# Stick-breaking attention as a running product in an eight-core Trainium2 encoder layer

**Profile.** How to read it: one execution, slowest core, us unless ns; L and a number is a source line. 1 busy time by engine, 2 the same in 40 slices (tenths; PEclk the granted TensorE clock), 3 DMA queues, 4 the chain that set the end, 5 groups by cost and what they waited for, 6 DMA issues and landing times.

```text
span 1367.0 us, 17180 instructions; the slowest of 8 cores (1353.8 to 1367.0 us)
## 1 busy us (share of the span) xinstructions
PE 1101.8 (81%) x5165; PEld 465.5 (34%) x5264; DVE 691.8 (51%) x816; ACT 680.4 (50%) x1023; POOL 81.6 (6%) x111
## 2 busy tenths in 40 slices
PE   2696977766777666669949969799999969999993
PEld 1342322222222211224424424344444424444441
DVE  4466667677777787763413429644301073340106
ACT  4435778788889999982212229733301023330102
POOL 0100000000001000000010010001010100101000
PEclk9998999999998898899979989899999989999997
DMA  9800000000006001010060073445445474544503
GB/s 262 162 1 0 1 1 1 1 1 1 1 1 93 1 1 32 1 55 38 1 92 1 1 142 106 78 62 87 69 74 80 67 179 62 82 73 71 84 1 123
DMA packets 55143, 74.81 MB, mean 55 GB/s; under 512 B 3216, under 2 KB 48400, under 8 KB 55056
## 3 DMA queue, kind: packets, MB, share of 16 engines
q0 software_dynamic: 46992, 46.27, 23.0%
q1 hardware_dynamic: 8064, 27.44, 5.7%
HBM read 111.59 MB, written 8.39 MB: 88 GB/s over the span
## 4 chain that ended last, share of the span: by engine, by line
PE 63%; issue 13%; ACT 11%; DVE 9%; DMA 3%; ACTq 0%; DVEq 0%; POOL 0%; SPq 0%; POOLq 0%
PE pp L466 16%; PE pp L481 12%; ACT RX L536 6%; PE pp L316 6%; PE pp L406 4%; PE pp L446 4%; PE pp L411 4%; DVE RX L657 3%; PE pp L355 3%; PE pp L486 2%; PE pp L423 2%; PE pp L418 2%; PE pp L344 2%; PE pp L318 2%; PE pp L361 1%
## 5 line engine op out<-in xcount | busy, mean ns | idle before, releaser
L466 PE MATMUL pp<-R,WS 128*128 128x512 bf16 x1003 | 226.3, 386 | 14.1 <-DVE RX L737 12.3
L525 ACT ACTIVATE RX<-pp 128x1024 f32<-128x1024 f32 (+3 forms) x160 | 142.8, 893 | 72.1 <-PE pp L348 49.4
L481 PE MATMUL pp<-WS,R 128*128 128x512 bf16 x752 | 166.2, 379 | 3.5 <-DVE R L720 2.1
L536 ACT ACTIVATE RX<-RX,ST 128x1024 bf16<-128x1024 f32 (+3 forms) x160 | 161.7, 1010 | 0.2
L720 DVE TENSOR_TENSOR R<-pp,GB 128x512 bf16<-128x512 f32 x128 | 88.4, 692 | 136.4 <-ACT GB L586 136.4
L586 ACT ACTIVATE GB<-pp 128x512 f32<-128x512 f32 x128 | 76.3, 597 | 147.4 <-PE pp L466 142.8
L466 PEld LDWEIGHTS pp<-R,WS 128*128 128x128 bf16 x1024 | 101.2, 99 | 139.1 <-issue 22.5
L531 ACT ACTIVATE RX<-RX 128x1024 bf16<-128x1024 f32 (+3 forms) x160 | 147.4, 921 | 1.4 <-DVE RX L657 1.4
L344 PE MATMUL pp<-R 64*128 64x512 bf16 (+3 forms) x320 | 61.5, 373 | 88.6 <-DVE RX L657 86.9
L355 PE MATMUL pp<-RX,CBF 128*128 128x512 bf16 (+3 forms) x309 | 89.3, 370 | 43.4 <-ACT RX L536 40.4
L657 DVE TENSOR_TENSOR RX<-pp,RX 128x1024 f32<-128x1024 f32 (+2 forms) x80 | 85.2, 1065 | 49.2 <-PE pp L355 42.5
(11 more groups left out here) (111 smaller groups left out, 1144.3 us busy)
## 6 DMA issues: line engine op xcount, KB each, us to landing
WS<-w_up POOLq DMA_DIRECT2D x32, 512.0 KB, 7.4
WS<-w_down POOLq DMA_DIRECT2D x32, 512.0 KB, 6.6
RX<-x SPq DMA_DIRECT2D x26, 512.0 KB, 18.3
out<-RX SPq DMA_DIRECT2D x16, 512.0 KB, 2.8
WS<-w_in POOLq DMA_DIRECT2D x8, 512.0 KB, 13.1
WS<-w_gate POOLq DMA_DIRECT2D x8, 512.0 KB, 8.8
R<-x SPq DMA_DIRECT2D x6, 512.0 KB, 7.0
GB<-gains SPq DMA_DIRECT2D x4, 512.0 KB, 7.5
```

The source lines that it names most:

```text
L466: i = e.matmul(bank(b), wv[:, k, (g // 2) * 128:(g // 2) * 128 + 128], hT[:, half, k, s * 512:(s + 1) * 512], start=k == 0, stop=k == 7)
L481: i = e.matmul(bank(t), AT[:, fc, t * 128:(t + 1) * 128], wv[:, fl, :], start=fc == 0, stop=False)
L525: e.activation(E_[n % 2][:, :, c0:512], z3(n % 2)[:, :, c0:512], AF.Exp).then_inc(e_d, 1)
L536: e.activation(SP_[n % 2][:, :, c0:512], E_[n % 2][:, :, c0:512], AF.Ln, bias=ONEC).then_inc(sp_d, 1)
```

**Timings so far.**

- time, median of 3 runs: 1376.14 us
- the three times: 1374.62, 1376.14, 1529.56 us
- time of the profiled execution: 1368.49 us
- its span, slowest core: 1367.0 us
- spans of the 8 cores: 1353.8 to 1367.0 us
- TensorE matmul busy: 1101.8 us (81%)
- VectorE busy: 691.8 us (51%)
- ScalarE busy: 680.4 us (50%)
- GpSimd busy: 81.6 us (6%)

**Task.**

```python
def stick_breaking_attention(q, k, v):
    """q, k, v: (B, H, S, hd). Strictly causal stick-breaking attention:
    A[t,s] = sigmoid(z_ts) * prod_{s<j<t} (1 - sigmoid(z_tj)), s < t"""
    ...
    z = jnp.einsum('bhqd,bhkd->bhqk', qb, kb).astype(jnp.float32) * scale
    mask = jnp.arange(t1)[None, :] < jnp.arange(t0, t1)[:, None]
    log_1mb = jnp.where(mask, jax.nn.log_sigmoid(-z), 0.0)
    tail = lax.cumsum(log_1mb, axis=3, reverse=True) - log_1mb
    attn = jnp.where(mask, jnp.exp(jax.nn.log_sigmoid(z) + tail), 0.0)
    outs.append(jnp.einsum('bhqk,bhkd->bhqd', attn.astype(vb.dtype), vb))
```

**Patch.** Attention no longer goes through logarithms. With the keys running away from the query, the product of (1 - sigmoid(z)) over the keys passed is a running product r, and the weight of a key is the difference of two neighbours of r. The sequence is reversed on the host, in and out, so that this order is the order of the free axis; the pooling mixer and the order of the projections are turned around with it. A step now has two heads, 128 queries on the partitions and up to 512 keys on the free axis; there are again 160 steps with the same widths. ScalarE writes sigmoid(-z) over the scores in PSUM, VectorE scans each head from there (multiply by the next element, then maximum with a mask) into SBUF, GpSimd subtracts neighbours into bf16, TensorE transposes the weights block by block, ScalarE copies them to SBUF, and TensorE multiplies them with the values in blocks of 128 queries.

```diff
+STEPS = []
+for _p, _s in enumerate(SPANS):
     for _hp in range(4):
-        _kbs = list(range(4 * _j + 3, -1, -1))
-        for _i, _kb in enumerate(_kbs):
-            TILES.append(dict(j=_j, hp=_hp, kb=_kb, c0=max(0, 128 * (_kb - 4 * _j)), first=_i == 0,
-                              last=_i == len(_kbs) - 1, diag=_kb >= 4 * _j, chain=4 * _j + _hp))
-NTL = len(TILES)
-CHAIN_END = [n for n, t in enumerate(TILES) if t["last"]]
+        for _q in range(4):
+            for _c in range(_s, 4):
+                STEPS.append(dict(p=_p, s=_s, hp=_hp, q=_q, c=_c, diag=_c == _s, c0=128 * _q if _c == _s else 0,
+                                  first=_q == 0 and _c == _s, last=_q == 3 and _c == 3, grp=4 * _p + _hp))
+NST = len(STEPS)
...
+        RR = [RX[:, 6144 + i * 1026:7170 + i * 1026].rearrange("p (h n) -> p h n", h=2) for i in range(2)]
+        AA = [RXb[:, 16400 + i * 1024:17424 + i * 1024].rearrange("p (h n) -> p h n", h=2) for i in range(3)]
+        ATS = [RXb[:, 28800 + i * 1024:29824 + i * 1024].rearrange("p (h n) -> p h n", h=2) for i in range(2)]
+        MSK = RX[:, 15424:16064]
         OACC = bank(6)
+
+        def tps(n):
+            return bank(4 + n % 2).bitcast(BF16).rearrange("p (h n) -> p h n", h=2)
 
         def z3(zb):
             return PP[zb][:].rearrange("p (h n) -> p h n", h=2)
...
+            for n in range(NST):
+                t = STEPS[n]
+                r, c0 = RR[n % 2], t["c0"]
+                e.wait_ge(rc_d, n + 1)
+                e.wait_ge(sc_d, 2 * n + 2)
+                if n >= 3:
+                    e.wait_ge(tr_d, n - 2)
+                e.tensor_tensor(out=AA[n % 3][:, :, c0:512], in0=r[:, :, c0:512], in1=r[:, :, c0 + 1:513],
+                                op=ALU.subtract).then_inc(su_d, 1)
+                if n == NST - 24:
...
-                e.wait_ge(ht1, max(4 * (PROJ[g][3] if PROJ[g][0] == "fm" else 0) + 4, 9 + g if g < 8 else 0))
+                e.wait_ge(ht1, NT)
...
             def qk(n):
-                t = TILES[n]
-                j, hp, kb, c0 = t["j"], t["hp"], t["kb"], t["c0"]
+                t = STEPS[n]
+                s, hp, q, c, c0 = t["s"], t["hp"], t["q"], t["c"], t["c0"]
                 if n >= 2:
-                    e.wait_ge(arg_d, n - 1)
-                if t["first"] and j:
-                    e.wait_ge(lev, 12 * (j - 1) + 5 + hp)
+                    e.wait_ge(sc_d, 2 * n - 2)
+                if t["p"]:
+                    e.wait_ge(lev, 12 * (t["p"] - 1) + 5 + hp)
+                qs, ks = s * 512 + q * 128, c * 512
                 for hd in range(2):
                     rows = slice(64 * hd, 64 * hd + 64)
-                    i = e.matmul(PP[n % 2][:, hd * 512 + c0:hd * 512 + 512], KT[rows, hp, kb * 128:(kb + 1) * 128],
-                                 QT[rows, hp, j * 512 + c0:(j + 1) * 512], start=True, stop=not t["diag"])
-                if t["diag"]:
+                    i = e.matmul(PP[n % 2][:, hd * 512 + c0:hd * 512 + 512], QT[rows, hp, qs:qs + 128],
+                                 KT[rows, hp, ks + c0:ks + 512], start=True, stop=True)
+                i.then_inc(qk_d, 1)
+
+            def tr(n):
+                t = STEPS[n]
+                e.wait_ge(su_d, n + 1)
+                if n >= 2:
+                    e.wait_ge(ev_d, n - 1)
+                for hd in range(2):
+                    for b in range(t["c0"] // 128, 4):
+                        i = e.transpose(tps(n)[:, hd, b * 128:b * 128 + 128], AA[n % 3][:, hd, b * 128:b * 128 + 128], ident)
+                i.then_inc(tr_d, 1)
+
+            def av(n):
+                t = STEPS[n]
+                hp, q, c, b0 = t["hp"], t["q"], t["c"], t["c0"] // 128
+                e.wait_ge(ev_d, n + 1)
+                if t["p"] and t["diag"]:
+                    e.wait_ge(lev, 12 * t["p"])
+                if t["first"] and t["grp"]:
+                    e.wait_ge(ot_d, t["grp"])
+                for b in range(b0, 4):
                     for hd in range(2):
-                        i = e.matmul(PP[n % 2][:, hd * 512 + c0:hd * 512 + c0 + 128], ident, maskneg, start=False, stop=True)
-                i.then_inc(qk_d, 1)
-
-            def tri(n):
-                c0, sp = TILES[n]["c0"], SP_[n % 2]
-                e.wait_ge(sp_d, n + 1)
-                for hd in range(2):
-                    i = e.matmul(PP[n % 2][:, hd * 512 + c0:hd * 512 + 512], negtri, sp[:, hd, c0:512],
-                                 start=False, stop=True, skip_group_check=True)
-                i.then_inc(tri_d, 1)
-                if n:
-                    e.wait_ge(cc_d, cc_adds(n - 1))
-                for hd in range(2):
-                    i = e.matmul(PP[2][:, hd * 512 + c0:hd * 512 + 512], ones, sp[:, hd, c0:512], start=True, stop=True)
-                i.then_inc(tp_d, 1)
-
-            def av(n):
-                t = TILES[n]
-                c0, hp, kb = t["c0"], t["hp"], t["kb"]
-                e.wait_ge(att_d, n + 1)
-                if kb >= 4:
-                    e.wait_ge(lev, 12 * (kb // 4 - 1) + 9 + kb % 4)
-                if t["first"] and t["chain"]:
-                    e.wait_ge(ot_d, t["chain"])
-                for hd in range(2):
-                    i = e.matmul(OACC[64 * hd:64 * hd + 64, c0:512], VV[:, kb, (2 * hp + hd) * 64:(2 * hp + hd) * 64 + 64],
-                                 ATT[n % 2][:, hd, c0:512], start=t["first"], stop=t["last"], skip_group_check=True)
+                        i = e.matmul(OACC[64 * hd:64 * hd + 64, q * 128:q * 128 + 128],
+                                     VV[:, 4 * c + b, (2 * hp + hd) * 64:(2 * hp + hd) * 64 + 64],
+                                     ATS[n % 2][:, hd, b * 128:b * 128 + 128], start=t["first"] and b == b0,
+                                     stop=t["c"] == 3 and b == 3, skip_group_check=True)
                 i.then_inc(av_d, 1)
 
             e.wait_ge(dev, NDENSE)
-            qk(0)
-            for n in range(NTL + 2):
-                if n + 1 < NTL:
-                    qk(n + 1)
-                if n < NTL:
-                    tri(n)
-                if n >= 2:
-                    av(n - 2)
+            for n in range(NST + 3):
+                if n < NST:
+                    qk(n)
+                if 2 <= n < NST + 2:
+                    tr(n - 2)
+                if n >= 3:
+                    av(n - 3)
                 for g in LATE_AT.get(n, []):
...
-            for n in range(NTL + 2):
-                if n < NTL:
-                    c0 = TILES[n]["c0"]
+            for n in range(NST + 2):
+                if n < NST:
+                    c0 = STEPS[n]["c0"]
                     e.wait_ge(qk_d, n + 1)
-                    if n >= 2:
-                        e.wait_ge(sp_d, n - 1)
-                    e.activation(E_[n % 2][:, :, c0:512], z3(n % 2)[:, :, c0:512], AF.Exp).then_inc(e_d, 1)
+                    e.activation(z3(n % 2)[:, :, c0:512], z3(n % 2)[:, :, c0:512], AF.Sigmoid, scale=-1.0).then_inc(sg_d, 1)
                 if n >= 2:
-                    m, c1 = n - 2, TILES[n - 2]["c0"]
-                    e.wait_ge(arg_d, m + 1)
+                    m, c1 = n - 2, STEPS[n - 2]["c0"]
+                    e.wait_ge(tr_d, m + 1)
                     if m >= 2:
                         e.wait_ge(av_d, m - 1)
-                    e.activation(ATT[m % 2][:, :, c1:512], ARG[m % 2][:, :, c1:512], AF.Exp).then_inc(att_d, 1)
-                if n < NTL:
-                    e.wait_ge(e_d, n + 1)
-                    if n >= 2:
-                        e.wait_ge(tp_d, n - 1)
-                    e.activation(SP_[n % 2][:, :, c0:512], E_[n % 2][:, :, c0:512], AF.Ln, bias=ONEC).then_inc(sp_d, 1)
+                    e.activation(ATS[m % 2][:, :, c1:512], tps(m)[:, :, c1:512], AF.Copy).then_inc(ev_d, 1)
             e.wait_ge(s_bgt, 16)
-            e.wait_ge(att_d, NTL)
+            e.wait_ge(av_d, NST)
...
-                    c = CCS[t["chain"] % 2][:, :, c0:512]
-                    e.wait_ge(tri_d, n + 1)
+            e.wait_ge(s_msk, 16)
+            for n in range(NST + 4):
+                if n < NST:
+                    t = STEPS[n]
+                    c0, r, prev = t["c0"], RR[n % 2], RR[(n - 1) % 2]
                     if n >= 2:
-                        e.wait_ge(att_d, n - 1)
-                    if t["first"]:
-                        e.wait_ge(cz_d, t["chain"] + 1)
+                        e.wait_ge(su_d, n - 1)
+                    if t["diag"]:
+                        e.memset(r[:, :, c0:c0 + 1], 1.0).then_inc(rc_d, 1)
                     else:
-                        e.wait_ge(cc_d, cc_adds(n - 1))
-                    e.tensor_tensor(out=ARG[zb][:, :, c0:512], in0=z3(zb)[:, :, c0:512], in1=c, op=ALU.subtract).then_inc(arg_d, 1)
-                    if not t["last"]:
-                        e.wait_ge(tp_d, n + 1)
-                        e.wait_ge(arg_d, n + 1)
-                        e.tensor_tensor(out=c, in0=TP3[:, :, c0:512], in1=c, op=ALU.add).then_inc(cc_d, 1)
```

(122 more changed lines are left out.)

14 lines of the change are left out of this document (removed).

**Forecast.** VectorE's scans and a loop through all engines both bound a full step, taken as 2.85 us. Attention: 320 + 85 + 54 + 18 = 477 us for 482; kernel 1372 us, range 1330 to 1425.

**Outcome.** The kernel now needs 2.0% more time.

The changed kernel takes 1402.26 us (median; 1400.68 to 1403.33) against 1375.38 us before: a ratio of 1.0198, 95% interval 1.0178 to 1.0218, or 27 us slower. In some executions the cores of one die run at a lower clock and the time is some per cent longer; all ratios and ranges here leave these out, while a median is over all executions. The profiled execution took 1403.33 us, its slowest core 1401.8 us.

A forecast was written before the change was run, and what follows sets the result against it.

The forecast's parts named there:

- the price of a full step: Attention, full steps: two slow scans on VectorE, 2.45 us, about 2.7 us with carry and wait; 2.85 us taken.
- a slowdown of GpSimd beside VectorE: Attention's subtraction: if GpSimd needs 2.9 us or slows down beside VectorE, the kernel ends near 1405 us.
- outputs and filling 18: Attention, output copies and filling of the loop: 18 us of the 477 us sum.
- the 85 us for narrow steps: Attention, the three narrow widths: 16 x (2.2 + 1.8 + 1.3) = 85 us.
- 54 for the 36 late projections: Projections standing inside the attention loop: 36 x 1.5 = 54 us, by estimate.
- The second limit: Attention, loop through all engines with TensorE in order: 8.35 us for three steps, 2.8 each, with subtraction at 2.3.
- the scan's rate: VectorE's scans of 512 in attention: 1.23 us each in the slow case taken, 0.69 us if they stream.
- The forecast's reason: VectorE's scan: every product waits one more slot for the one before, so 512 elements cost as much as 1024.

**Why the prediction was wrong.**

The forecast was 1372 us, no real gain; the kernel took 1402 us, 27 us more than before. The engine that would set the pace, VectorE, and the price of a full step were read rightly. What stands between the full steps was priced too low: the group ends and the narrow steps.

**The main cause, with its number.** Attention takes 510.3 us and not 481.8 us. Before, a full tile was 3.21 us of work for ScalarE; now a full step takes 2.80 us of VectorE's time. By 112 of them that saves 46 us. Everything else in the stage then costs 197 us where it cost 122, about 74 us more. Experiments undo 27.6 us of this, with two edits. At the end of a group (one block of 512 queries, one pair of heads, 16 in all) VectorE copies the output block out of PSUM late; the next group's values wait for this on TensorE, which works in order, and behind them the next scores and the sigmoid. VectorE idles 1.56 to 2.37 us for it, 15 times, 30.4 us. And the carry, VectorE's copy of two elements from one step to the next, takes 0.17 us ordinarily, but when it starts while GpSimd subtracts it ends with the subtraction: 35 of 96 carries are longer, by 29.3 us in all. With the output copy one step earlier and the carry on ScalarE, attention fell from 510.3 to 482.7 us, and the kernel took 1373.9 and 1375.6 us, against 1374.8 to 1379.6 us for the kernel before on the same chip. So these two edits give back the whole loss against the kernel before. Not all of it is waiting: they also take the ordinary carries off VectorE, and full steps in a row then took 2.53 us instead of 2.80. The runs do not part this share from that of the held carries.

**Together they give more than one by one.** Moving the output copy alone gave 12.3 us of attention (1391.3 us): where the copy now pushed a carry behind the start of the subtraction, the carry took 1.62 us, and the long carries rose from 29.3 to 34.4 us over the usual. Moving the carry alone gave 9.4 us (1394.7 us): VectorE's wait for the sigmoid grew from 53 to 84 us. Both gave 27.6 us, 5.9 us more than the sum. The Trainium skill, page "SBUF — State Buffer", section "Who interferes with whom", says that VectorE and GpSimd take a shared pair of ports as an exclusive lock for a whole instruction, that a VectorE copy can need it, and that an instruction with at most one SBUF input outside the two-port modes does not. The trace agrees: 34 of 35 long carries end 0.02 to 0.04 us after a subtraction and the last 0.06 us after GpSimd's weight loads, while the scans, which read one full-width tensor in SBUF, the mask, take 1262 ns on average beside it. No run tried the carry in another form on VectorE, so that it is the ports rests on these ends and on the page. The forecast named a slowdown of GpSimd beside VectorE as its way to the slower side, with 1405 us; that this is close to 1402 is chance, since the subtraction took 1.89 us and not 2.9, and it was VectorE that was held, by GpSimd.

**The step that failed: "outputs and filling 18", and with it the 85 us for narrow steps.** The forecast for attention was a sum of 320 us for full steps, 85 for narrow ones (384, 256 and 128 keys), 54 for the 36 late projections and 18 for outputs and filling, 477 us. Against it stands, from the trace and the runs:

| term | forecast, us | found, us | from |
|---|---|---|---|
| 112 full steps | 320 | 314 | 2.80 us each in a row |
| narrow steps | 85 | 115 | 16 x 7.2 us, the trace |
| late projections | 54 | 31 | the run with all 36 ahead of attention |
| outputs and filling | 18 | 51 | the trace, as below |

These 511 us stand against the 510.3 measured. Outputs and filling are 15 output copies (10 us), the idle time for the sigmoid behind them (30.4 us), the held carries between the two (4.1 us), and 6.5 us before the first scan and ahead of the last output copy. The sum had no place for the idle time. The narrow steps without a late projection or an output copy in them took 2.29, 2.67 and 2.22 us on average, 7.2 us for the three where the sum had 2.2 + 1.8 + 1.3 = 5.3. Those 5.3 us were VectorE's own time. But in 12 of the 16 groups a narrow step follows a full one, whose products wait in one of only two buffers, and the step behind must wait for their subtraction. The changed kernel's timeline at a step of 128 keys:

```profile
525.00 0.06 DVE L628 MEMSET RX<- 128x2 f32 x1
525.15 0.74 DVE L638 TENSOR_TENSOR_SCAN RX<-pp,RX 128x128 f32<-128x128 f32 x2
525.25 2.46 POOL L214 TENSOR_TENSOR RX<-RX 128x1024 bf16<-128x1024 f32 x2 [0.91 <-DVE RX L628]
...
527.31 0.42 DVE L631 COPY RX<-RX 128x2 f32<-128x2 f32 x1 [1.43 <-POOL RX L214]
```

From memset to carry is 2.3 us, where the sum had 1.3, and the carry is held as well. The terms for narrow steps and for outputs and filling are counted from the trace; no run isolates the narrow steps. The late projections were set 23 us too high, which hid a part of the miss.

**The second limit that was not there.** The forecast also had a loop through all engines at 2.8 us a step, with 2.3 us for the subtraction, so that both limits met. The subtraction took 1.89 us, and in full steps in a row VectorE waits for nothing. With an element-wise maximum in place of the scans, full steps took 2.1 us on average through the same loop; with the 1.1 us more that the scans add once in three steps, an estimate of the loop is 2.5 us at most. The 2.85 us came out right by the scans alone; that the loop gave the same number is chance.

**Why there was so little to gain: the scan's rate.** This part of the forecast held. A scan of 512 takes 1262 ns (1.23 us forecast), where the element-wise operation on the same operands takes 685 ns. With the scans replaced by that maximum, so that no running product is computed, the kernel took 1323.7 us and attention 430.1 us: the rate costs 80 us. The Trainium skill, page "DVE: opcode table, instruction layouts, handler registers and perf-mode slots", section "6. Datapath and trigger behaviour", says that the built-in scan runs at half throughput; the trace agrees, with 1262 ns to 685 ns. The forecast's reason, that a product cannot start before the last is done, was not tested.

**Work that was hidden before.** The same 36 projections cost 31.3 us in the new loop and 19.5 us in the old one, measured by computing them ahead of attention in either kernel. This is 12 us of the 74 above. That VectorE, which moves them out of PSUM, had more idle time before (busy 351 of 481 us, now 407 of 511) is the likely reason; no run tested it.

**What is ruled out, and what stays open.** TensorE's granted clock was 0.52 from 450 to 600 us, half clock (1.2 GHz) nearly throughout, against 0.90 before the change. It does not explain the loss: full steps in a row took 2.80 us there with VectorE waiting for nothing, the idle time behind the first output copy was 2.22 us at a clock of 1.00 and behind a late one 2.35 us at half clock, and with both edits the loss was gone while the clock in attention stayed at 0.70. Whether a full clock would shorten the waits that are left was not tried. The start of the stage, 3.4 us later, is explained only for 1.28 us, the load of the sigmoid's table.

**What to carry to other kernels.**

When a recurrence moves to the vector engine, price its steady step, and then look at every small thing that engine does between steps, and ask which queue stands behind it. A copy of two elements in SBUF that started beside a GpSimd subtraction of 1.89 us took up to 1.7 us here, so issue it first, or give it to another engine: on ScalarE it took 0.20 us. Where a short step follows a long one, ask whether the slower engine behind has freed the buffer. Test such waits together as well as one by one: here the single edits gave 12.3 and 9.4 us, and both 27.6.

**What the runs showed of the hardware.**

- A copy of two elements on VectorE took 0.17 us when it started ahead of GpSimd's subtraction, up to 1.71 us when it started behind it, and 2.02 us once beside GpSimd's issues of weight loads; a 512-element copy out of PSUM next to the same subtraction kept its 0.66 us.
- GpSimd's subtraction of two fp32 operands into bf16 took 1893 ns for 1024 elements per partition, 1466 for 768, 1039 for 512 and 612 for 256: 1.67 ns per element and 185 ns besides. The forecast had 2.3 us.
- The scan of 512 fp32 elements from PSUM took 1262 ns, of 384 943 ns, of 256 678 ns and of 128 410 ns; the element-wise maximum on the same operands 685, 553, 421 and 287 ns.
